# Squares of six norms summed on VectorE, and the places of weights' high parts released by halves

**Profiler page.** How to read it: one execution, slowest core, us unless ns; L and a number is a source line. 1 busy time by engine, 2 the same in 40 slices (tenths; PEclk the granted TensorE clock), 3 DMA queues, 4 the chain that set the end, 5 groups by cost and what they waited for, 6 DMA issues and landing times.

```text
span 3334.3 us, 56385 instructions
## 1 busy us (share of the span) xinstructions
PE 3235.1 (97%) x23252; PEld 2988.0 (90%) x23252; DVE 2123.7 (64%) x3326; ACT 1779.6 (53%) x2858; POOL 687.2 (21%) x288
## 2 busy tenths in 40 slices
PE   6999999999999989999999999999999999999999
PEld 6889999998888889999998887989999979899998
DVE  7755956657777557946655566576655456765554
ACT  4535556654454545566654554555456445555562
POOL 0002986650000005976620000002000000020000
PEclk9979999999999999999999999999999999999999
DMA  7533554458887434544456655433544734254355
GB/s 263 177 127 127 184 176 141 144 183 277 273 276 252 159 119 146 184 159 142 144 191 195 197 192 173 152 105 118 178 151 162 191 103 141 89 180 175 126 178 139
DMA packets 265523, 565.87 MB, mean 170 GB/s; under 512 B 15470, under 2 KB 94002, under 8 KB 264498
## 3 DMA queue, kind: packets, MB, share of 16 engines
q1 hardware_dynamic: 265268, 562.25, 51.0%
HBM read 561.16 MB, written 1.05 MB: 169 GB/s over the span
## 4 chain that ended last, share of the span: by engine, by line
PE 88%; DVE 5%; ACT 2%; POOL 2%; DMA 1%; issue 1%; SPq 0%; DVEq 0%; ACTq 0%
PE ps L425 8%; PE ps L426 8%; PE ps L427 8%; PE ps L2133 7%; PE ps L2134 7%; PE ps L2135 7%; PE ps L2217 7%; PE ps L2218 7%; PE ps L2219 7%; PE ps L2183 3%; PE ps L457 3%; POOL uvr_split L2540 2%; PE ps L459 2%; DVE ring_split L533 1%; PE ps L595 1%
## 5 line engine op out<-in xcount | busy, mean ns | idle before, releaser
L2540 POOL TENSOR_TENSOR uvr_split<-uvr,high_split 128x1024 fp32r<-128x1024 f32 x172 | 423.8, 2467 | 992.5 <-ACT high_split L2264 992.5
L2135 PE MATMUL ps<-consts_sb_split,uvr_split 128*128 128x256 f32 x2048 | 570.8, 279 | 0.0
L2264 ACT ACTIVATE high_split<-uvr 128x1024 fp32r<-128x1024 f32 x342 | 361.0, 1056 | 231.7 <-PE ps L2219 179.6
L427 PE MATMUL ps<-uvr_split,ring_split 128*128 128x256 f32 x1680 | 469.8, 280 | 0.0
L2134 PE MATMUL ps<-ht_split,high_split 128*128 128x256 f32 x1440 | 403.8, 280 | 0.0
L2218 PE MATMUL ps<-uvr_split,hot_split 128*128 128x512 f32 x1024 | 398.4, 389 | 0.0
L2133 PE MATMUL ps<-consts_sb_split,high_split 128*128 128x256 f32 x1376 | 393.1, 286 | 3.0 <-ACT big L581 1.6
L533 DVE TENSOR_TENSOR ring_split<-big,high_split 128x1024 fp32r<-128x1024 f32 (+1 forms) x195 | 261.7, 1378 | 208.0 <-ACT high_split L521 206.9
L533 DVE TENSOR_TENSOR ring_split<-big,hot_split 128x1024 fp32r<-128x1024 f32 (+3 forms) x194 | 258.5, 1368 | 209.2 <-ACT hot_split L521 208.4
L2135 PEld LDWEIGHTS ps<-consts_sb_split,uvr_split 128*128 128x128 f32 x2048 | 385.0, 188 | 0.0
L427 PEld LDWEIGHTS ps<-uvr_split,ring_split 128*128 128x128 f32 x1680 | 316.3, 188 | 0.0
(11 more groups left out here) (499 smaller groups left out, 8600.3 us busy)
## 6 DMA issues: line engine op xcount, KB each, us to landing
uvr<-peer_uv SPq DMA_DIRECT2D x512, 512.0 KB, 4.0
big<-mlp_w SPq DMA_DIRECT2D x32, 2048.0 KB
big<-w_in SPq DMA_DIRECT2D x26, 2048.0 KB
uvr<-mod_w SPq DMA_DIRECT2D x62, 512.0 KB, 6.5
big<-peer_w_q SPq DMA_DIRECT2D x8, 2048.0 KB
big<-hy_w_in SPq DMA_DIRECT2D x6, 2048.0 KB
big<-mod_w SPq DMA_DIRECT2D x18, 512.0 KB, 5.1
big<-mod_w SPq DMA_DIRECT2D x8, 1024.0 KB
```

What stands on the lines that cost most here:

```text
L427: m = mm(out, wl, x_high[:, k, :], start=False, stop=en)
L2135: return mm(out, w_low, x_high, start=False, stop=stop, **kw)
L2264: SE.activation(expert_high(L, e), expert(L, e), ACT.Copy).then_inc(S["expert_high"], 1)
L2540: GE.tensor_tensor(expert_low(L, j), expert(L, j), expert_high(L, j).bitcast(F32), ALU.subtract)\
```

**Starting point.**

| | before |
|---|---|
| median of three runs | 3341.54 us (3333.59 to 3343.31) |
| the profiled execution | 3336.12 us |
| its span | 3334.3 us |
| granted TensorE clock, mean | 0.985 of full speed |
| TensorE matmul busy | 3235.1 us (97%) |
| VectorE busy | 2123.7 us (64%) |
| ScalarE busy | 1779.6 us (53%) |
| GpSimd busy | 687.2 us (21%) |
| TensorE's share of the chain that ended last | 88% |

**Task.**

```python
def rmsnorm(x, w):
    xf = x.astype(jnp.float32)
    y = xf * lax.rsqrt(jnp.mean(xf * xf, axis=-1, keepdims=True) + EPS)
    return (y * w.astype(jnp.float32)).astype(x.dtype)

# first model, each layer
x = x + g1 * y                                   # y: hybrid or MLA mixer, ends with o @ w_out
h = rmsnorm(x, norm_ffn[layer]) * (1.0 + sc2) + sh2
x = x + g2 * peer_ffn(h, ...)
# second model, each layer
h = h + mixed @ w_out[i]
h = h + memory_cross_attention(rmsnorm_2(h, ln_x[i]), ...)     # ends with o @ wo
hn = rmsnorm_2(h, ln_mlp[i])
h = h + jnp.square(jax.nn.relu(hn @ mlp_w1[i])) @ mlp_w2[i]
```

**Modification.** At six norms VectorE adds the squares of the chunks elementwise, and TensorE multiplies the sum by the matrix of ones. At four norms (before PEER and before MLP) chunks 0 to 5 are summed into chunk 0 while the projection's last piece runs, and TensorE takes that sum and the last two chunks in three products behind the projection. At the two norms before cross-attention all eight are summed, and one product is left; there ScalarE makes each bank's squares between the high parts of weights. The second part: when TensorE has finished the half of a piece that was converted first, it signals so, and ScalarE may write the first half of the new piece there before the old one is finished.

```diff
@@ -327,6 +327,13 @@
             return high_place[p % 2][:, 0:like.free_size()].rearrange("p (c n) -> p c n", c=like.shape[1])
 
         halves_of = []
+        half_done = {}
+        blocks_used = [0]
+
+        def half_used(m, p):
+            m.then_inc(S["half_used"], 1)
+            blocks_used[0] += 1
+            half_done[p] = ("half_used", blocks_used[0])
 
         def in_halves(v, by_rows):
             if by_rows:
@@ -425,6 +432,10 @@
                             mm(out, wh, x_high[:, k, :], start=st, stop=False)
                             mm(out, wh, x_low[:, k, :], start=False, stop=False)
                             m = mm(out, wl, x_high[:, k, :], start=False, stop=en)
+                            if by_chunks and len(blocks) == 1 and kk == w_low.shape[1] // 2 - 1:
+                                half_used(m, p)
+                        if not by_chunks and n0 == 0 and len(blocks) == 2 and c % 2 == 0:
+                            half_used(m, p)
                         if not by_chunks or half:
                             c += 1
                             if c % 2 == 0 or c == left:
@@ -458,6 +469,8 @@
                            skip_group_check=True)
                         m = mm(ps[:, b, 0:T], w_low[:, kk, :], x_pairs[:, k, 0, :], start=False, stop=(k == kc - 1),
                                skip_group_check=True)
+                        if kk == kc // 4 - 1:
+                            half_used(m, p)
                     if half:
                         m.then_inc(S[filled[pool]], 1)
                         frees(b, reader)
@@ -512,12 +525,15 @@
             split_at["high"] += 1
             i = pieces[p][0]
             SE.wait_ge(S[f"weights_in_{i % RING}"], weights_in(i))
-            if p >= 2:
-                SE.wait_ge(S[piece_done[p - 2][0]], piece_done[p - 2][1])
             w = piece(p, big)
             n, two, by_rows = halves_of[p]
             whole = [high_part(p, w)], [w]
-            for dst, src in zip(*([in_halves(v[0], by_rows) for v in whole] if two else whole)):
+            by_half = two and p >= 2 and p - 2 in half_done and halves_of[p - 2][1:] == (two, by_rows)
+            for k, (dst, src) in enumerate(zip(*([in_halves(v[0], by_rows) for v in whole] if two else whole))):
+                if by_half and k == 0:
+                    SE.wait_ge(S[half_done[p - 2][0]], half_done[p - 2][1])
+                elif p >= 2 and (k == 0 or by_half):
+                    SE.wait_ge(S[piece_done[p - 2][0]], piece_done[p - 2][1])
                 SE.activation(dst, src, ACT.Copy).then_inc(S["w_high"], 1)
 
         def split_low():
@@ -635,29 +651,38 @@
             m.then_inc(S["tile_for_act"], 1)
             frees(b, "roots")
 
-        norm_bank = []
-
-        def norm_begun_pe(sq):
-            norm_bank.append(acquire("act"))
-            for c in range(DC - 2):
-                if c % 2 == 0:
-                    TE.wait_ge(S["squares"], S.nth(TE, "squares"))
-                mm(ps[:, norm_bank[0], 0:T], C["ones"], sq[:, c, :], start=(c == 0), stop=False, skip_group_check=True)
-
         def norm_ended_pe(sq):
-            b = norm_bank.pop()
+            b = acquire("act")
+            S.nth(TE, "squares", DC // 2 - 1)
+            TE.wait_ge(S["squares_summed"], S.nth(TE, "squares_summed"))
+            mm(ps[:, b, 0:T], C["ones"], sq[:, 0, :], start=True, stop=False, skip_group_check=True)
             TE.wait_ge(S["squares"], S.nth(TE, "squares"))
             for c in (DC - 2, DC - 1):
                 m = mm(ps[:, b, 0:T], C["ones"], sq[:, c, :], start=False, stop=(c == DC - 1), skip_group_check=True)
             m.then_inc(S["tile_for_act"], 1)
             frees(b, "roots")
 
-        def output_steps_pe(steps, sq):
-            for _ in range(DC // 2 - 1):
-                next(steps)
-            norm_begun_pe(sq)
-            for _ in steps:
-                pass
+        def summed_norm_pe(sq):
+            b = acquire("act")
+            S.nth(TE, "squares", DC // 2)
+            TE.wait_ge(S["squares_summed"], S.nth(TE, "squares_summed"))
+            mm(ps[:, b, 0:T], C["ones"], sq[:, 0, :], start=True, stop=True).then_inc(S["tile_for_act"], 1)
+            frees(b, "roots")
+
+        squares_at = []
+
+        def squares_made(c):
+            squares_at.append(S.nth(SE, "squares", 0))
+
+        def add_squares_dve(sq, c0, last):
+            VE.wait_ge(S["squares"], squares_at.pop(0))
+            if c0 == 0:
+                return
+            VE.tensor_tensor(sq[:, 0:2, :], sq[:, 0:2, :], sq[:, c0:c0 + 2, :], ALU.add).then_inc(S["dve_step"], 1)
+            VE.wait_ge(S["dve_step"], S.nth(VE, "dve_step"))
+            if last:
+                VE.tensor_tensor(sq[:, 0, :], sq[:, 0, :], sq[:, 1, :], ALU.add).then_inc(S["squares_summed"], 1)
+                VE.wait_ge(S["squares_summed"], S.nth(VE, "squares_summed"))
 
         def block_norm_act(sq, rs, parts=None, meanwhile=None):
 
@@ -668,6 +693,8 @@
                     SE.wait_ge(S[parts], S.nth(SE, parts))
                 SE.activation(sq[:, c:c + 2, :], x[:, c:c + 2, :], ACT.Square).then_inc(S["squares"], 1)
                 SE.wait_ge(S["squares"], S.nth(SE, "squares"))
+                if parts == "residual_in" and c < DC - 2:
+                    squares_made(c)
             if parts:
                 SE.wait_ge(S["x_new"], S.nth(SE, "x_new"))
             roots_act(rs, 1, D)
@@ -1461,7 +1488,8 @@
                     norm_pe([[c] for c in range(4)], 4, C["ones"], z.sq)
                 if 1 <= i <= GH:
                     turn(i - 1)
-            output_steps_pe(split_steps("hy_out", z.h_high, h_low, DC, D, "dve", "residual_in", first="x_split"), zp.sq)
+            for _ in split_steps("hy_out", z.h_high, h_low, DC, D, "dve", "residual_in", first="x_split"):
+                pass
 
         def hybrid_act():
             z = zh
@@ -1779,6 +1807,9 @@
                 if b < 2:
                     split_low()
                 gated_bank(b, mod_cols(0, 2))
+                if b == 2:
+                    for k in range(3):
+                        add_squares_dve(zp.sq, 2 * k, k == 2)
             x_complete()
 
 
...
@@ -3340,7 +3375,7 @@
             next(keys)
             split_linear("mix_out", z.mix_high, z.mix_low, DC, D, "dve", "residual_in", first="mixer_low")
             next(keys)
-            block_norm_pe(z.sq)
+            summed_norm_pe(z.sq)
             next(keys)
             next(values_of)
             norm_pe([[2 * i, 2 * i + 1] for i in range(4)], 8, C["ones"], z.sq)
...
@@ -3425,11 +3461,11 @@
                 split_high()
             proj_in(xk[0])
             proj_in(xk[1])
-            for _ in range(4):
+            for c in range(0, DC, 2):
                 split_high()
-            for c in range(0, DC, 2):
                 SE.wait_ge(S["residual_in"], S.nth(SE, "residual_in"))
                 norm_squares(x[:, c:c + 2, :], z.sq[:, c:c + 2, :])
+                squares_made(c)
             SE.wait_ge(S["x_new"], S.nth(SE, "x_new"))
             proj_in(xk[2])
             roots_act(z.rs, 1, D)
@@ -3500,7 +3536,10 @@
             for b in range(4):
                 residual_bank(b)
                 split_low()
+                if b > 0:
+                    add_squares_dve(z.sq, 2 * (b - 1), False)
             x_complete()
+            add_squares_dve(z.sq, 6, True)
             split_low()
             block_norm_dve(z.rs, V["ln_x"][:, 8 * L:8 * L + 8], name="h_part")
             split_low()
...
```

More of the change, by code:

```diff
@@ L1922, in mla_pe @@
                 between(g)
-            output_steps_pe(split_steps("mla_out", z.h_high, h_low, DC, D, "dve", "residual_in", first="x_split"), zp.sq)
+            for _ in split_steps("mla_out", z.h_high, h_low, DC, D, "dve", "residual_in", first="x_split"):
+                pass
         def mla_act():
@@ L3412, in cross_pe @@
             values(3)
-            output_steps_pe(split_steps("x_o", z.h_high, h_low, DC, D, "dve", "residual_in", first="x_split"), z.sq)
+            for _ in split_steps("x_o", z.h_high, h_low, DC, D, "dve", "residual_in", first="x_split"):
+                pass
         def mem_tile(L):
@@ L3555, in cross_dve @@
                 residual_bank(b)
+                if b == 2:
+                    for k in range(3):
+                        add_squares_dve(z.sq, 2 * k, k == 2)
             x_complete()
```

**Estimate beforehand.** The prediction took TensorE, 97% busy, to bound the kernel where the change acts. Its terms, 11.3 + 6.6 - 1 + 1 = 18 us off 3341.5, gave 3324 us, range 3315 to 3334.

**Outcome.** The edit saved 0.56% of the run time.

The changed kernel takes 3321.97 us, the median of six runs (3318.52 to 3328.53), against 3340.60 us for the kernel before, also the median of six. The ratio is 0.9944 with a 95% interval of 0.9930 to 0.9958: 18.6 us, and by the interval 14 to 23 us, faster.

A forecast was written before the change was run, and what follows sets the result against it.

The forecast's parts named there:

- TensorE bounds the kernel at these places, so what leaves its row leaves the time: At the output projections before the norms: TensorE is 97% busy in an unbroken row of matmuls, interrupted by the sums of squares.
- Six products at each of four norms are worth 2.83 us, 11.3 in all: Before PEER and MLP: taking six chunks' ones products out of TensorE's row saves 4 x 2.83 = 11.3 us.
- The one product that replaces the six hides behind the projection: At the four norms: it stands beside the last two chunks, where TensorE already waits at most 1.8 us per norm.
- Seven products at each of two norms are worth 6.6 us, less 1 us of waits for a late sum: After the mixing projection: seven of eight products go, saving 2 x 7 x 0.47 = 6.6 us; 1 us off for waits.
- The release by halves is worth 1 us: Earlier return of halves at ordinary projections: 1 us saved, as TensorE waits for VectorE's split only 2.5 us.
- The additions fit in VectorE's idle time: At the norms after the mixing projection: VectorE idles 2 us between pieces, enough for additions of about 0.7 us.
- Slower, if VectorE's waits for squares held up the weight splits: Cross stages: four pieces each held up 3.5 us, 28 us lost against 11 saved, giving 3358 us; chance of slower 0.03.
- the two main ones: The savings from removed products: 11.3 us at four norms and 6.6 us at the two after the mixing projection.
- the 1 us taken off: At the two norms after the mixing projection: 1 us subtracted from the saving for TensorE's waits.
- the 1 us added: At the ordinary projections: 1 us of saving credited to the earlier return of halves.

**Why the prediction was right.**

The main cause of the measured 18.6 us is that TensorE no longer runs 38 float32 products in the middle of its row of matmuls. With 38 idle products of the same shape put back at the same six places, and all else of the change kept, the kernel took 3336.4 us, 0.9996 of the time before (0.9984 to 1.0007), against 0.9944 with the change. A seam is the time from the start of the last projection matmul in front of a norm's products to the start of the first one behind them.

- **TensorE bounds the kernel at these places, so what leaves its row leaves the time.** Right. The seams between the projection matmuls around the six norms went from 17.92 us in all (2.95, 2.95, 3.38, 2.63, 3.38, 2.63) to 1.18 us (four of 0.11 or 0.12, two of 0.36): 16.7 us.
- **Six products at each of four norms are worth 2.83 us, 11.3 in all.** Nearly right: 10.7 us. The first place was taken for all four. The two PEER norms gave 2.83 us each, the two MLP norms 2.52; six idle products, which wait for nothing, took 2.40 us, so the rest, 0.43 and 0.12 us, went with waits for squares. The product itself was put at 0.47 us with this wait in it; an idle one took 0.40.
- **The one product that replaces the six hides behind the projection.** Right. It runs while TensorE waits for the squares of the last bank. From the last projection matmul to the first of the next layer it was 5.76 and 5.91 us at the PEER norms and is 5.54 and 5.55 us; at the MLP norms it is 5.14 before and after. The 0.6 us less at the PEER norms, which the prediction didn't have, hang on TensorE's clock. In the kernel before, the last two products took 1.35 and 1.50 us at a granted clock of 0.78 and 0.70, which is a fall from 2.4 to 1.2 GHz in their midst; at a clock of 1.00 they take 1.13 us. With the halves alone, and the norms as before, they took 1.13 us at the second place, and the whole 5.54 us, as in every kernel with the sums. So it is not shown that the change saved these 0.6 us.
- **Seven products at each of two norms are worth 6.6 us, less 1 us of waits for a late sum.** Together they were worth 6.0 us, and the wait did not come. By the prediction's own figures it should not have: the sum of squares was put at 5.3 us after the last residual began and TensorE at 5.6, so the 1 us had no row behind it. The sum stood at 5.07 us, and TensorE came 0.26 us later. The margin is that thin: without the release by halves TensorE waited 0.4 us at each of the two.
- **The release by halves is worth 1 us.** As a size it was near the truth, but by luck: the reason was wrong. The prediction gave it a share of TensorE's waits for weight splits (VectorE's subtraction that makes the low part). Alone, on the kernel before, it gave nothing (1.0008, 0.9998 to 1.0018), and the one such wait of 0.8 us early in the second model stands there too; that wait is absent with the sums and without the halves, so it isn't the halves that take it away. (It stands in all three kernels with products in the middle of the row and in none of the three without; why is open.) What the halves do is the 0.8 us at the two cross-attention norms, already within the 6.0 us, seen only in the trace and too little for the timing (0.9948 without them).
- **The additions fit in VectorE's idle time.** Right. With them left out the kernel took 3323.2 us, which is no time back, and the seams stayed as in the change.
- **Slower, if VectorE's waits for squares held up the weight splits.** It did not happen: TensorE's waits for VectorE's splits come to 5.8 us in all in the profile before and in the one after. Single ones moved: the 0.8 us just named is gone, one at 2376 us is 1.17 instead of 0.80 us.

The seams make 16.7 us, inside the 14 to 23 us of the timing. The forecast saving of 18 us lies nearer to the measured 18.6 than its terms deserve: the two main ones were 0.6 us too high each, the 1 us taken off and the 1 us added cancelled each other, and the interval of the timing is wider than any of these differences. The one pair of profiles differs by 13.7 us only. 3.6 us had been lost by 203 us, ahead of the first changed norm: from 184 to 202 us the granted clock of TensorE was 0.59 in the changed kernel's profile and 0.78 in that of the kernel before, so more of that stretch ran at 1.2 instead of 2.4 GHz. That this was not the change was seen in the kernel without the additions, which is the same up to there and ran those microseconds as the kernel before did. Stretches far from the six norms moved as much: from behind the second PEER norm into the second model (1229.16 to 2122.12 us before, 1224.59 to 2121.26 us after) the changed kernel's profile lost another 3.7 us. So the sum of the terms is not proved by the difference of two spans.

**What to carry to other kernels.**

When one engine is busy without a break, everything that stands in its row costs its full time, however small it is: 38 small reductions were worth 0.6%, because they could be done as additions on an engine that idles between pieces anyway. Move a reduction over chunks off TensorE where the chunks arrive one by one, leave the last chunks as products of their own where the sum would come late (as at four norms here; no run tried the full sum there), and check in the trace how far the sum stands ahead of the matmul that needs it. Work that starts earlier, as the copies by halves do, is worth only what someone downstream waited for: look for that wait first.

**What the runs showed of the hardware.**

- A float32 product of a 128 x 128 and a 128 x 256 operand took 0.40 us in a row, a product of the split operands of the same shape 0.117 us, 3.4 times less; both are from start to start at a granted clock of 1.00. The Trainium skill's "FP8 and Floating Point Precision", under TensorE Precision Notes, says that true FP32 takes four passes through the array; the trace agrees in direction, at 3.4 times and with two records for a product.
- VectorE's pair of split subtractions took 2.36 us alone and 4.04 us while GpSimd subtracted too, both from SBUF. In the timeline of the kernel before, VectorE and then GpSimd:

```profile
2311.43 2.36 DVE L533 TENSOR_TENSOR ring_split<-big,hot_split 128x1024 fp32r<-128x1024 f32 x2 [0.53 <-ACT hot_split L521]
2317.97 4.04 DVE L533 TENSOR_TENSOR ring_split<-big,high_split 128x1024 fp32r<-128x1024 f32 x2 [4.17 <-ACT high_split L521]
```

```profile
2316.16 2.54 POOL L545 TENSOR_TENSOR rest_split<-big,rest_split 128x512 fp32r<-128x512 f32 x2
2319.48 3.69 POOL L545 TENSOR_TENSOR rest_split<-big,rest_split 128x512 fp32r<-128x512 f32 x2 [0.78 <-ACT rest_split L540]
```

The wait of TensorE of 0.8 us for a split (at 2319.84 us) falls into this stretch. The Trainium skill's "SBUF — State Buffer", under "SBUF: two separate sides", says that a VectorE operation with two SBUF inputs and a GpSimd operation that reads SBUF take turns on a shared port pair; the longer subtraction agrees with that, but no run here took GpSimd's work away.
- The same 512 matmuls of the last MLP projection took 88.6 us from the first start to the last in the kernel before (from 3239.1 us) and 90.3 us in the kernel with halves alone (from 3245.6 us), both at a granted clock of 1.00 with TensorE busy throughout. In each of the six profiles it was one of these two times, 88.6 us in three and 90.3 us in three, the changed kernel among the first. The difference builds up evenly, 3.3 ns at each matmul. Why is open; such differences between executions are as large as the effects of the smaller parts of this change, so those were read from seams and not from spans.
